# A decoder layer on one core: VectorE's order of convolution taps, a short convolution and the start of a block inverse

### What is the reference?

```python
def _conformer_conv(pa, conv_a, conv_a_bias, ln_a_g, ln_a_b):
    val, gate = jnp.split(pa, 2, axis=-1)
    hid = val * jax.nn.sigmoid(gate)
    hid = _causal_dwconv(hid, conv_a) + conv_a_bias          # 31 taps, 256 channels
    return jax.nn.silu(_layer_norm(hid, ln_a_g, ln_a_b))

def _short_conv(pd, conv_d):
    gb, gc, hd = jnp.split(pd, 3, axis=-1)
    return gb * _causal_dwconv(gc * hd, conv_d)              # 3 taps, 256 channels

def _token_mixers(u, w_in, w_out, ...):
    proj = u @ w_in
    pa, pb, pc, pd = jnp.split(proj, [...], axis=-1)
    y_a = _conformer_conv(pa, ...)
    y_b = _rg_lru(pb, ...)         # 4-tap convolution, gates, linear scan
    y_c = _rwkv7_mix(pc, ...)      # state S_t = S_{t-1} diag(w_t) - (S kk)(kk a)^T + v k^T
    y_d = _short_conv(pd, conv_d)
    return jnp.concatenate([y_a, y_b, y_c, y_d], axis=-1) @ w_out

x = _layer_norm(ALPHA * x + (1.0 + g1) * mix, ...)
x = _layer_norm(ALPHA * x + (1.0 + g2) * _moe_ffn(u, ...), ...)
```

### What does the change do?

All 62 taps of the first convolution now stand ahead of the evacuation of projection tiles 19 and 20; six of them stood behind `yd` before. The third convolution, which stood directly behind tile 20, is cut in its two channel tiles; these are done in the second half-round, ahead of VectorE's updates of levels 1 and 3, and the product `yd` ahead of those of level 4. GpSimd waits for `yd` before it carries the halos over.

```diff
-                tap(34)
+                tap(40)
 
                 for ct in range(2):
                     need(dve, PE, ("proj", 19 + ct))
@@
                 if it == 0:
                     rows_mod(range(EARLY + 6, MC))
-                need(dve, AC, ("evac", 16))
-                for ct in range(2):
+
+                def conv_d(ct):
                     a = tmp[6][:, ct, :]
                     do(dve.tensor_scalar(a, pd[:, ct, HALO_D:], cvc("conv_d", 4 + ct), None, ALU.mult))
                     for k in range(2):
                         do(dve.scalar_tensor_tensor(out=a, in0=pd[:, ct, k:k + TB], scalar=cvc("conv_d", 2 * k + ct), in1=a,
                                                     op0=ALU.mult, op1=ALU.add))
-                do(dve.tensor_tensor(flat(yd), flat(yd), flat(tmp[6]), ALU.mult), "yd")
-                tap(6)
 
                 def between(w, lv):
@@
+                    if (w, lv) in ((1, 1), (1, 3)):
+                        conv_d(lv // 2)
+                    if (w, lv) == (1, 4):
+                        need(dve, AC, ("evac", 16))
+                        do(dve.tensor_tensor(flat(yd), flat(yd), flat(tmp[6]), ALU.mult), "yd", wait=False)
                     if (w, lv) == (1, 2):
@@
                 need(pool, DV, "conv_a")
+                need(pool, DV, "yd")
                 do(pool.tensor_copy(hid[:, :, 0:HALO_A], hid[:, :, TB:TB + HALO_A]), wait=False)
```

### What did one profiled run look like?

One profiled execution on the slowest core, in us unless ns is written; L12 is line 12 of the kernel. 1 busy time (PEld: TensorE's weight loads), 2 busy tenths in 40 slices (PEclk: granted clock), 3 DMA queues, 4 the chain that ended last, 5 costly groups with the idle time before them and its releaser, 6 DMA issues. The chain is left out here.

```text
span 3301.0 us, 60484 instructions
## 1 busy us (share of the span) xinstructions
PE 3011.0 (91%) x17420; PEld 2167.7 (66%) x17421; DVE 2079.2 (63%) x3375; ACT 1052.5 (32%) x1718; POOL 1056.2 (32%) x1352
## 2 busy tenths in 40 slices
PE   7988999899989998978799999999999999999980
PEld 3436554655465546557688888887777888888770
DVE  1275678667867786655466576666666666565647
ACT  0122222222222222231244453444444444344421
POOL 2002030203020302015344454444554454444543
PEclk8989999999999998979899999999999999999995
DMA  8520221022102210133687788788888888788865
GB/s 300 183 83 35 109 73 55 2 109 73 55 2 110 73 55 2 46 129 76 207 228 226 216 260 240 211 236 266 249 247 245 248 224 254 197 254 229 254 140 216
DMA packets 111487, 529.54 MB, mean 160 GB/s; under 512 B 15316, under 2 KB 15444, under 8 KB 90762
## 3 DMA queue, kind: packets, MB, share of 16 engines
q1 hardware_dynamic: 53116, 334.53, 27.1%
q0 software_dynamic: 55888, 188.58, 24.8%
q10 hardware_dynamic: 2368, 4.81, 0.4%
HBM read 408.19 MB, written 119.69 MB: 160 GB/s over the span
## 5 line engine op out<-in xcount | busy, mean ns | idle before, releaser
L532 PE MATMUL bank<-arena 128*128 128x512 f32 x1344 | 592.6, 599 | 8.2 <-DVE arena L1009 8.2
L1550 PE MATMUL bank<-w_high,xt_high 128*128 (+1 forms) x1416 | 569.8, 402 | 15.1 <-DVE xt_low L1750 13.8
L1550 PE MATMUL bank<-w_high,xt_low 128*128 (+1 forms) x1416 | 557.6, 394 | 0.0
L1550 PE MATMUL bank<-w_low,xt_high 128*128 (+1 forms) x1416 | 555.9, 393 | 0.0
L532 PEld LDWEIGHTS bank<-arena 128*128 128x128 f32 x1344 | 254.1, 192 | 326.9 <-issue 314.8
L1788 DVE SCALAR_TENSOR_TENSOR yo<-bank,list_w,g2p 128x512 f32<-128x512 f32 x320 | 225.3, 745 | 274.5 <-POOLq L1990 157.5
L1732 DVE TENSOR_TENSOR w_low<-raw,w_high (+1 forms) x260 | 305.9, 1220 | 103.3 <-ACT w_high L1658 101.8
L1973 POOL DMA_INDIRECT y_acc<-yo,sidx x176 | 303.3, 1723 | 84.2 <-POOL sidx L1971 82.4
L1568 PE MATMUL bank<-w_high,ht_high 128*128 (+1 forms) x704 | 294.4, 418 | 35.7 <-issue 18.9
L1550 PEld LDWEIGHTS bank<-w_high,xt_high 128*128 128x128 f32 x1416 | 269.1, 190 | 72.2 <-issue 20.7
L1658 ACT ACTIVATE w_high<-raw (+1 forms) x260 | 260.2, 1052 | 150.2 <-issue 132.6
(11 more groups left out here) (452 smaller groups left out, 4594.7 us busy)
## 6 DMA issues: line engine op xcount, KB each, us to landing
raw<-in_w SPq DMA_DIRECT2D x65, 2048.0 KB, 10.8
raw<-in_w SPq DMA_DIRECT2D x65, 1024.0 KB, 7.4
arena<-in_w_in SPq DMA_DIRECT2D x28, 1536.0 KB, 7.6
wout<-in_w_mod SPq DMA_DIRECT2D x8, 2048.0 KB, 9.6
arena<-in_w_mod SPq DMA_DIRECT2D x4, 2048.0 KB, 10.9
arena<-in_xt SPq DMA_DIRECT2D x4, 2048.0 KB, 12.1
factors<-in_x SPq DMA_DIRECT2D x16, 512.0 KB, 13.1
u_rows<-tmp SPq DMA_DIRECT2D x16, 512.0 KB, 2.6
```

The source lines that it names most:

```text
L532: mm = pe.matmul(bank[n % 4][:, :], wb[g % 2][:, c, (n % GRP) * P:(n % GRP + 1) * P], ut[:, c, :], start=(c == 0), stop=(c == DC - 1))
L1550: mm = pe.matmul(bank[2 + q][:, :], xt_p[q][xp][:, k, :], w13p[wp][:, bass.ds(par * DC + k, 1), :].rearrange("p a n -> p (a n)"), start=(k ...
```

### How fast was the old version?

| what | value |
|---|---|
| three runs, median | 3317.38 us (3315.62 to 3326.65) |
| the profiled execution: its time, its span | 3302.76 us, 3301.0 us |
| granted TensorE clock, mean of the span | 0.961 |
| TensorE / VectorE / ScalarE / GpSimd busy | 91% / 63% / 32% / 32% |
| 33 taps of the fourth block, ahead of tile 19's evacuation (starting at 1215.71 us) | 21.95 us |
| six taps of the fourth block, after `yd` (starting at 1252.75 us) | 8.10 us |

### What did the forecast say?

VectorE was taken to set the pace where the change acts. A gain of 3 x 7.2 = 21.6 us less a price of 10.4 us gave 11 us less: 3306.5 us, range 3298 to 3314 us.

### What happened to the run time?

The edit saved 0.64% of the run time.

| | before | after |
|---|---|---|
| median of 20 runs each | 3319.28 us | 3299.89 us |
| the profiled execution's span | 3301.0 us | 3296.1 us |
| VectorE busy | 2079.2 us | 2058.8 us |
| granted TensorE clock, mean of the span | 0.961 | 0.967 |

Ratio 0.9936, 95% interval 0.9917 to 0.9955: 0.64% faster, 19 us by the medians. The forecast was 3306.5 us, range 3298 to 3314. Single executions of one kernel spread over 37 to 38 us, and the profiled execution before is 16.5 us under its median, so the two profiled spans are 5 us apart while the medians are 19.

A forecast was written before the change was run, and what follows sets the result against it.

The forecast's parts named there:

- The main cause: Ahead of the masked Gram copies: TensorE's 6.6 us wait goes in three of four blocks, 19.8 us together.
- the gap ahead of tile 20: VectorE's 6.23 us gap before tile 20: six taps fit there at 0.67 us each, 4.0 us instead of 8.1.
- the clock: Copies and first products after TensorE's wait: without the idle, about 0.6 us more saved per block, in three blocks.
- the price of the convolution put into the second half-round: Between levels: 5.3 us more work, 2.85 us hidden by idle; 2.6 us per block with contention, 10.4 us in four.
- The accounting by idle time: Second half-round: VectorE's idle 0.95 us before level 1 and 1.90 us before level 3 absorbs part of 5.3 us.
- The strongest rival named: Inserted operations slowed beside GpSimd's masks, no idle absorbing them: 28 us paid against 19.8 won, 3325 us; slower by over 0.3%: 0.06.

### Why was the prediction right in direction and too small in size?

The time of 3299.89 us lies within the stated 3298 to 3314 us, 1.9 us from its lower end, and the gain of 19.4 us by the medians (0.64%) is 1.8 times the 11 us forecast. Being faster by over 0.3% had been given 0.52, against 0.42 for less.

**The main cause held.** The kernel is faster because TensorE no longer stands still ahead of the masked copies that open the block inverse. Before, VectorE ran the third convolution, its product and six taps between the last projection tile and these copies, and TensorE waited 6.6 us for them in three of the four blocks. With the change the copies start exactly that much earlier: 233.3 instead of 239.9 us behind the end of the block before, three times, 19.8 us in all. The forecast had the same 19.8 us, and that nothing would be won here in the first block, where TensorE comes late by itself; there the copies moved by 0.4 us. When extra passes of the convolution made the copies 4.2, 7.1 and 11.3 us late again, the blocks grew from about 324 to 330, 333 and 338 us.

**The taps fit where they were said to fit.** In the gap ahead of tile 20 the six taps cost nothing: 40 taps ran in 26.59 us, 0.67 us each, and although tile 19 left its bank late (1229.96 us, 3.5 us before tile 20) the copies came at the same 233.3 us as in a kernel that left the six taps behind tile 20. The forecast had tile 19's bank free 3.7 us later without a consequence: it was 3.4 us, counted from the block before, and it had none.

**The step that failed is the size of two terms.** First, the clock: the forecast gave 0.6 us per block for what the slower clock costs behind the wait, 1.8 us in all. Measured, the stretch from the copies to VectorE's work for level 2 shrank from 14.6 to 14.8 us to 12.5 to 13.2 us in three blocks, and over the four blocks 5.3 us went. TensorE's first products and the granted clock show why. The fourth block, the sixteen products behind the copies, before and after:

```profile
1264.72 3.67 PE L649 MATMUL bank<-arena 128*128 128x64 f32 x16
```

```profile
1245.65 2.00 PE L649 MATMUL bank<-arena 128*128 128x64 f32 x16
```

The 8 us behind the wait in the second and third block before, and 8 us from the same copies on after (length, TensorE busy and count, granted clock, DMA share, GB/s):

```profile
602.00:610.00 8.00, 7.66 (x96) 0.78 0.01 2
932.00:940.00 8.00, 7.54 (x84) 0.71 0.00 0
```

```profile
595.00:603.00 8.00, 7.05 (x101) 1.00 0.01 2
920.00:928.00 8.00, 6.55 (x96) 1.00 0.01 3
```

In the fourth block it is 0.50 before and 1.00 after. So the lower clock stood behind each of the three waits, but for different times: about 4 us in the second and third block, where the sixteen products took 2.12 and 2.44 us, and 10 us in the fourth. The three blocks saved 1.6, 1.4 and 2.3 us in the stretch. With a wait of only 4.2 us put back, by four extra passes of the convolution ahead of the copies, the stretch took 14.6 to 14.8 us again, and in two of three blocks the sixteen products took 3.67 us. The Trainium skill (TensorE: Matmul & The Clock Gate, "What's actually happening") has an idle array at 1.2 GHz and a busy one at 2.4 GHz; this case's rows agree, with 0.50 behind the wait and 1.00 without it.

I had read the low clock in the row of one block and priced it by a guess. The first block, where TensorE never waited for these copies, had 13.60 us for the same stretch, against 14.6 to 14.8 in the others, and would have given at least 1.0 us per block. At least, for that block was not free of the low clock: about 10 us behind the copies' start the clock fell for some 4 us there too (0.56 and 0.59 in the stretches 281 to 283 and 283 to 285 us), and with the change it does so in all four blocks. In a kernel that moved only the taps it did not fall in the fourth block, and the stretch took 12.04 us.

Second, the price of the convolution put into the second half-round: forecast 2.6 us per block, 10.4 in all, measured 7.6 in all against the kernel before. The accounting by idle time was good: work of about 5.3 us, idle time of 0.95 and 1.90 us to hide it, both used up, and in the third block, where the clock stayed at full speed in both kernels, the stretch from the second half-round's copies to the sum behind the inverse grew by 2.36 us (34.67 to 37.03). The rest is the clock: the same stretch takes 1.2 to 1.7 us longer in a block where it falls for a while, as near 1340 us before the change (0.81) and at 665 to 670 us after it (0.66). Before, this happened in all blocks but the third; after, in two. The rows of stretches show it for the kernel before, in the third and in the fourth block:

```profile
1006.00:1015.00 9.00, 7.42 (x134) 1.00 0.01 2
...
1337.00:1346.00 9.00, 7.40 (x112) 0.81 0.01 2
```

So part of the price did not show, since one block less had the slow clock: in the first block, 0.71 us was all that the stretch grew. Why it falls in one block and not in another was not tried. Against a kernel that moved only the taps, and so differs from the whole change in the convolution alone, the same stretches are 8.9 us longer and the four blocks 10.3 us. The forecast of this term is therefore nearer than the 7.6 us suggest, and which blocks the clock fell in was luck.

**The sum.** 19.8 + 5.3 - 7.6 = 17.5 us from the first block's copies to the fourth's end, against 11 us forecast; the medians are 19.4 us apart, with an interval of 15 to 28 us. What is left between 17.5 and 19.4 us is within that interval and is not explained by any mark. Two other kernels bear the marks out: with the taps alone moved they say 27.7 us and the medians 26.3, with the convolution alone 17.4 and 16.6.

**What neither the forecast nor the change saw.** Either half of the change is enough. Between tile 20's evacuation and the first Gram products there is room for about 8.6 us of VectorE's work; 15.3 us stood there. Taking out the taps alone (a kernel that did only this took 3285.8 us, ratio 0.9915) or the convolution alone (3295.5 us, 0.9944) removed the whole wait, and the first did so without the second half-round's price. The four blocks took 1080.0 us before, 1062.5 with both moves, 1062.6 with the convolution alone and 1052.2 with the taps alone. The strongest rival named, that the inserted work would run at the slowed pace with no idle time to absorb it, was wrong on both counts, as the fourth block shows: GpSimd's last two masks of that round ran from 1294.96 to 1298.37 us and the first pass began at 1297.41, so only its first instruction was slowed (1.24 us instead of 0.49); and the idle time was used.

### What carries over to other kernels?

Measure how long the waiting engine waits, and take no more work from ahead of the hand-over than that: the first move out of a path pays, the second finds the wait gone and only pays its price at the new place. Put moved work where the engine idles and nobody waits for it (here ahead of the last projection tile), not between steps that run back to back. Price a removed wait of TensorE as the wait plus what the clock loses behind it, and take the second part from a block of the same trace that had no wait; read the granted clock in every block, since one row of one block (0.50 for 8 us) did not stand for the others (0.78 and 0.71).

### What did the runs show of the hardware?

- Two VectorE operations beside GpSimd: six taps (two inputs in SBUF) took 8.10 us beside GpSimd's masks of the levels. In the kernel with the convolution alone moved they took 4.06 us, the pace of the undisturbed ones; there they began beside GpSimd's memset, whose line shows no input (1229.83 to 1232.49 us), and had ended before the masks began at 1238.13. The masks suffered too, as GpSimd's timeline of the kernel before and of the kernel after shows for the same four (6.50 and 4.96 us):

```profile
1244.85 2.66 POOL L1364 MEMSET arena<- 128x3072 f32 x1 [86.07 <-PE bank L532]
1253.14 6.50 POOL L1373 TENSOR_TENSOR arena<-arena,levm 128x512 f32<-128x512 f32 x4 [5.64 <-ACT arena L931]
```

```profile
1233.44 2.66 POOL L1367 MEMSET arena<- 128x3072 f32 x1 [83.90 <-PE bank L532]
1241.73 4.96 POOL L1376 TENSOR_TENSOR arena<-arena,levm 128x512 f32<-128x512 f32 x4 [5.64 <-ACT arena L931]
```

- The masked copies, with one input in a TensorE bank, were not slowed: in the kernel after eight took 3.88 us, beside the masks, and in the kernel before four took 1.97 us when the masks had ended.
- The convolution's first tensor_scalar took 2.18 us where it met GpSimd's memset and 0.49 us where it did not; it ended 0.3 us after the memset. VectorE's line of the kernel before:

```profile
1245.60 2.18 DVE L1192 TENSOR_SCALAR tmp<-pd,cv 128x512 f32<-128x512 f32 x1
```

  The Trainium skill (SBUF — State Buffer, "Who interferes with whom") has VectorE in its two-port modes, which tensor_scalar can enter, and GpSimd share one pair of ports that the first to issue holds for its whole instruction. The end of the 2.18 us with the memset's end agrees with it.
- Behind a wait of 4.2 us the lower clock stood in each of three blocks, and behind one of 7.2 us it cost no more (about 1.8 us each). Behind 11.3 us the clock was 0.50 for 15 us (1290 to 1305 us) and cost 3.4 us.
- Where the low clock behind the wait was short, it fell again: in the second block before the change it was 0.50 and 0.62 in the stretches 602 to 604 and 604 to 606 us, 1.00 from 606 to 612, and 0.58 and 0.56 from 612 to 616. In the fourth it was 0.50 from 1261 to 1271 us and 0.97 to 1.00 up to 1275.
